# First residual rows completed in the mixing part, last normalisation in two VectorE operations

**Profiler page.** One profiled execution on the slowest core, in us unless ns is written; L12 is line 12 of the kernel. 1 busy time (PEld: TensorE's weight loads), 2 busy tenths in 40 slices (PEclk: granted clock), 3 DMA queues, 4 the chain that ended last, 5 costly groups with the idle time before them and its releaser, 6 DMA issues.

```text
span 1350.2 us, 26544 instructions; the slowest of 8 cores (1338.7 to 1350.2 us)
## 1 busy us (share of the span) xinstructions
PE 1146.5 (85%) x7999; PEld 621.4 (46%) x7999; DVE 797.4 (59%) x1674; ACT 574.9 (43%) x1188; POOL 436.1 (32%) x623
## 2 busy tenths in 40 slices
PE   2498979999984566299999977999999999899990
PEld 1255746655552332144544443555555555444440
DVE  0175747878873585123555564766666666177776
ACT  0165534546664222213354543655555555222222
POOL 2243553343433333044312110232231210175551
PEclk9798989999997677599999988999999999999995
DMA  9833391200002899899614242456464340423221
GB/s 133 124 55 67 103 176 48 69 26 17 15 25 51 137 182 154 128 174 146 134 63 106 68 122 47 48 69 88 63 79 48 32 48 1 136 83 121 94 102 54
DMA packets 143498, 116.02 MB, mean 86 GB/s; under 512 B 62678, under 2 KB 127618, under 8 KB 143298
## 3 DMA queue, kind: packets, MB, share of 16 engines
q0 software_dynamic: 104880, 56.02, 33.8%
q1 hardware_dynamic: 38482, 58.32, 13.7%
HBM read 140.04 MB, written 30.27 MB: 126 GB/s over the span
## 4 chain that ended last, share of the span: by engine, by line
PE 49%; DVE 4%; issue 2%; DMA 2%; ACT 1%; DVEq 0%; POOL 0%; ACTq 0%; POOLq 0%
PE psum L1614 23%; PE psum L1631 11%; PE psum L1517 7%; PE psum L1546 4%; PE psum L1529 2%; DMA arena<-wg 2%; PE psum L1534 1%; DVE arena L1802 1%; DVE arena L1864 0%; PE psum L1578 0%; DVE arena L1775 0%; ACT arena L1756 0%; DVE arena L1877 0%; PE psum L1556 0%; DVE arena L1785 0%
## 5 line engine op out<-in xcount | busy, mean ns | idle before, releaser
L1614 PE MATMUL psum<-arena 128*128 128x424 bf16 (+1 forms) x1760 | 316.9, 343 | 1.3 <-DVE arena L1830 0.7
L1614 PEld LDWEIGHTS psum<-arena 128*128 128x128 bf16 x1760 | 172.6, 98 | 145.4 <-issue 5.0
L624 PE MATMUL psum<-arena 128*128 128x512 bf16 (+3 forms) x952 | 201.4, 363 | 15.9 <-DMA arena<-wN 9.3
L1631 PE MATMUL psum<-arena 128*128 128x512 bf16 (+1 forms) x748 | 163.5, 381 | 3.8 <-DVE arena L1830 2.7
L793 ACT ACTIVATE arena<-psum,arena 128x256 bf16<-128x256 f32 (+1 forms) x320 | 115.9, 445 | 109.6 <-DVE arena L710 61.1
L577 POOL TENSOR_TENSOR arena<-arena 128x512 bf16<-128x512 f32 (+3 forms) x85 | 93.7, 1104 | 186.6 <-DVE arena L734 146.0
L624 PEld LDWEIGHTS psum<-arena 128*128 128x128 bf16 (+1 forms) x952 | 102.9, 118 | 88.0 <-issue 29.5
L1517 PE MATMUL psum<-arena 128*128 128x512 bf16 (+1 forms) x640 | 124.6, 349 | 20.8 <-PEq L922 19.2
L1843 DVE SCALAR_TENSOR_TENSOR arena<-arena 128x424 f32<-128x424 f32 (+1 forms) x110 | 70.9, 644 | 95.5 <-ACT arena L1739 84.1
L1768 DVE TENSOR_TENSOR arena<-psum,arena 128x512 f32<-128x512 f32 (+1 forms) x80 | 44.2, 592 | 125.3 <-PE psum L1529 112.5
L1631 PEld LDWEIGHTS psum<-arena 128*128 128x128 bf16 (+1 forms) x748 | 73.8, 99 | 92.8 <-issue 6.8
(11 more groups left out here) (203 smaller groups left out, 1720.9 us busy)
## 6 DMA issues: line engine op xcount, KB each, us to landing
arena<-cb POOLq DMA_DIRECT2D x64, 256.0 KB, 14.1
arena<-wup POOLq DMA_DIRECT2D x44, 256.0 KB, 5.3
arena<-xp SPq DMA_DIRECT2D x16, 512.0 KB, 3.8
z_scr<-arena SPq DMA_DIRECT2D x16, 512.0 KB, 2.7
arena<-z_scr SPq DMA_DIRECT2D x16, 512.0 KB, 3.7
y_p<-arena SPq DMA_DIRECT2D x16, 512.0 KB, 2.7
o_scr<-arena SPq DMA_DIRECT2D x48, 132.0 KB, 1.8
arena<-o_scr SPq DMA_DIRECT2D x16, 396.0 KB, 8.5
```

The source lines that it names most:

```text
L624: ins = pe.matmul(w_bank(key, nn, 0, 0, n), jb["x"](kc), jb["W"][:, kc, c0:c0 + nn], start=(kc == 0), stop=(kc == 7))
L1614: ins = pe.matmul(bank(PB[c % 4] + part, TT_), wu[j % 3][:, kc, part * 128:(part + 1) * 128], hT[:, kc, t0:t0 + TT_], start=(kc == 0), sto ...
L1631: ins = pe.matmul(bank(b0 + hf, 512, 0, 0, n), gT[:, j, s0:s0 + n], Wd[:, j, hf * 512:(hf + 1) * 512], start=(j == 0), stop=(j == NJ - 1))
```

**Old kernel.**

| what | value |
|---|---|
| time, median of 3 runs (lowest to highest) | 1353.12 us (1350.25 to 1354.01) |
| the profiled execution: its time, and its span on the slowest core | 1351.71 us, 1350.2 us |
| spans of the 8 cores | 1338.7 to 1350.2 us |
| TensorE busy, share of the span | 1146.5 us (85%) |
| VectorE | 797.4 us (59%) |
| ScalarE | 574.9 us (43%) |
| GpSimd | 436.1 us (32%) |
| TensorE busy by tenths in the last four fortieths of the span | 9, 9, 9, 0 |

**Task.**

```python
m = sigmoid(ga) * (oa @ w_br_a) + sigmoid(gb) * (ob @ w_br_b)
mix = m @ w_o
h = layernorm(ALPHA * x + mix, ln1_g, ln1_b)
u, v = split(h @ w_up)                      # 2 x 2816 columns
a = causal depthwise conv3(u)
f = (gelu(a) * v) @ w_down
y = layernorm(ALPHA * h + f, ln2_g, ln2_b)  # (z - mean) * rsqrt(var + eps) * g + b
```

**Change tried.** ScalarE writes the normalised row a second time in the mixing part, in float32 and in place of z; GpSimd, which has the gain and bias loaded into tiles that attention has left, multiplies and adds them there; and the completed row h goes to DRAM instead of z. The last stage reads h back, without ScalarE's and GpSimd's work on it. The last normalisation is written as ((z - mean) * g) * r + b, in two scalar_tensor_tensor operations of VectorE, with r the reciprocal of the square root; ScalarE keeps the square root alone.

```diff
+    ln_g = f32_at(K.OFF_OAT, 2 * NT).rearrange("p (c x) -> p c x", c=4)[:, :, 0:256]
+    ln_b = [f32_at(K.OFF_OBT, NT)...[:, :, 0:256], f32_at(K.OFF_QKV_END, 512)...]
 # sync
+            filled(sp, (0, 7, "rb"))
+            sp.wait_ge(p_pv, 1)
+            for c in range(4):
+                sp.dma_start(out=ln_g[:, c, :], in_=I["ln"][0:1, c * 256:(c + 1) * 256].partition_broadcast(128)).then_inc(d_lnb, 16)
+            for c in range(4):
+                sp.dma_start(out=ln_b[c // 2][:, c % 2, :], in_=I["ln"][1:2, ...].partition_broadcast(128)).then_inc(d_lnb, 16)
             for q, (_, s0, n) in enumerate(subs):
...
-                sp.wait_ge(v_z, 2 * q + 2)
-                sp.dma_start(out=z_scr[s0:s0 + n, :], in_=xs[q % NX][0:n, 0, :]).then_inc(d_z[q % NX], 16)
+                sp.wait_ge(o_h, 3 * q + 3)
+                sp.dma_start(out=h_scr[s0:s0 + n, :], in_=xs[q % NX][0:n, 0, :]).then_inc(d_z[q % NX], 16)
...
-                sp.dma_start(out=hb5[i % NH][0:n, 0, :], in_=z_scr[s0:s0 + n, :]).then_inc(d_hb[i % NH], 16)
+                sp.dma_start(out=hb5[i % NH][0:n, 0, :], in_=h_scr[s0:s0 + n, :]).then_inc(d_hb[i % NH], 16)
 # gpsimd
+            def affine(q):
+                n = subs[q][2]
+                rows = xs[q % NX][0:n, 0, :].rearrange("p (c x) -> p c x", c=4)
+                pool.wait_ge(a_hn, 2 * q + 2)
+                pool.tensor_tensor(out=rows, in0=rows, in1=ln_g[0:n, :, :], op=MUL).then_inc(o_h, 1)
+                pool.wait_ge(o_h, 3 * q + 1)
+                for hf in range(2):
+                    pool.tensor_tensor(out=rows[:, 2 * hf:2 * hf + 2, :], in0=rows[:, 2 * hf:2 * hf + 2, :], in1=ln_b[hf][0:n, :, :], op=ADD).then_inc(o_h, 1)
...   # in each slot, behind the sum of the two gates:
+                if sl["norm"] is not None:
+                    if sl["norm"] == 0:
+                        pool.wait_ge(d_lnb, 128)
+                    affine(sl["norm"])
...   # last stage
-                pool.wait_ge(a_h5, i + 1)
-                pool.tensor_tensor(out=t_, in0=t_, in1=lnb1[0:n, 0, :], op=MUL).then_inc(o_h5, 1)
-                pool.wait_ge(o_h5, 2 * i + 1)
-                pool.tensor_tensor(out=t_, in0=t_, in1=lnb1[0:n, 1, :], op=ADD).then_inc(o_h5, 1)
 # scalar, normalise(q)
                 act.activation(out=hb3[q % 2][0:n, 0, :], in_=zx[0:n, 0, :], func=AF.Identity, scale=rs[0:n, q, 0:1], bias=rs[0:n, q, 1:2]).then_inc(a_hn, 1)
+                act.activation(out=zx[0:n, 0, :], in_=zx[0:n, 0, :], func=AF.Identity, scale=rs[0:n, q, 0:1], bias=rs[0:n, q, 1:2]).then_inc(a_hn, 1)
 # scalar, last stage
-            for i in range(3):
-                residual_rows(i)
             for i, (_, s0, n) in enumerate(subs):
                 act.wait_ge(v_s5, 2 * i + 2)
                 act.activation(out=st5[0:n, 0, 14:15], in_=st5[0:n, 0, 13:14], func=AF.Sqrt, bias=EPS).then_inc(a_s5, 1)
-                act.wait_ge(v_r5, 2 * i + 2)
-                if i >= 2:
-                    act.wait_ge(d_y[i % 2], 16 * (i // 2))
-                act.activation(out=yb[i % 2][0:n, 0, :], in_=z5[0:n, 0, :], func=AF.Identity, scale=st5[0:n, 0, 14:15], bias=st5[0:n, 0, 15:16]).then_inc(a_y, 1)
-                if i + 3 < NSUB:
-                    residual_rows(i + 3)
 # vector, last stage
-                dve.wait_ge(o_h5, 2 * i + 2)
+                dve.wait_ge(d_hb[i % NH], 16 * (i // NH + 1))
...
+                dve.wait_ge(v_s5, 2 * i + 2)
+                if i >= 2:
+                    dve.wait_ge(d_y[i % 2], 16 * (i // 2))
+                dve.scalar_tensor_tensor(out=y, in0=z5[0:n, 0, :], scalar=st5[0:n, 0, 12:13], in1=lnb2[0:n, 0, :], op0=ALU.subtract, op1=MUL).then_inc(v_y, 1)
                 dve.wait_ge(a_s5, i + 1)
-                dve.reciprocal(out=st5[0:n, 0, 14:15], in_=st5[0:n, 0, 14:15]).then_inc(v_r5, 1)
-                dve.tensor_scalar(out=st5[0:n, 0, 15:16], in0=st5[0:n, 0, 12:13], scalar1=-1.0, scalar2=st5[0:n, 0, 14:15], op0=MUL, op1=MUL).then_inc(v_r5, 1)
-                dve.wait_ge(a_y, i + 1)
-                dve.tensor_tensor(out=y, in0=y, in1=lnb2[0:n, 0, :], op=MUL).then_inc(v_y, 1)
+                dve.reciprocal(out=st5[0:n, 0, 15:16], in_=st5[0:n, 0, 14:15]).then_inc(v_r5, 1)
                 dve.wait_ge(v_y, 2 * i + 1)
-                dve.tensor_tensor(out=y, in0=y, in1=lnb2[0:n, 1, :], op=ADD).then_inc(v_y, 1)
+                dve.wait_ge(v_r5, i + 1)
+                dve.scalar_tensor_tensor(out=y, in0=y, scalar=st5[0:n, 0, 15:16], in1=lnb2[0:n, 1, :], op0=MUL, op1=ADD).then_inc(v_y, 1)
```

More of the change, by code:

```diff
@@ L132, in build @@
     K.O = {n: nc.dram_tensor(n, s, F32, kind="ExternalOutput").ap() for n, s in OUT_SPECS}
-    K.z_scr = nc.dram_tensor("z_scr", [NT, D], F32).ap()
+    K.h_scr = nc.dram_tensor("h_scr", [NT, D], F32).ap()
     with ExitStack() as st:
@@ L156, in build @@
         K.OFF_P = A.off
+        K.OFF_OAT = (A.off + 63) // 64 * 64
         K.oaT = A.alloc([4, NT], BF16)
-        K.OFF_OBT = A.off
+        K.OFF_OBT = (A.off + 63) // 64 * 64
         K.obT = A.alloc([2, NT], BF16)
@@ L1233, in mix_ffn @@
     nc, A, I, O, bank, bank_bf, idb, ident = K.nc, K.A, K.I, K.O, K.bank, K.bank_bf, K.idb, K.ident
-    oaT, obT, z_scr, tiles = K.oaT, K.obT, K.z_scr, K.tiles
+    oaT, obT, h_scr, tiles = K.oaT, K.obT, K.h_scr, K.tiles
     A.at(0)
@@ L1281, in mix_ffn @@
     A.at(K.OFF_P2T)
-    lnb1 = A.alloc([2, D], F32)
     hb5_3 = A.alloc([1, D], F32)
@@ L1292, in mix_ffn @@
     assert A.off <= K.OFF_XT_END
+    f32_at = lambda off, n: K.arena_t[:, off // 2:off // 2 + 2 * n].bitcast(F32)
+    ln_g = f32_at(K.OFF_OAT, 2 * NT).rearrange("p (c x) -> p c x", c=4)[:, :, 0:256]
+    ln_b = [f32_at(K.OFF_OBT, NT).rearrange("p (c x) -> p c x", c=2)[:, :, 0:256], f32_at(K.OFF_QKV_END, 512).rearrange("p (c x) -> p c x", c=2)]
     wupv = I["wup"].rearrange("(kc p) n -> p kc n", p=128)
@@ L1342, in mix_ffn @@
     d_wg, d_wbr, d_wo = K.d_wg, K.d_wbr, K.d_wo
-    d_gc = K.sem("d_gc")
+    d_gc, d_lnb = K.sem("d_gc"), K.sem("d_lnb")
     d_xs = [K.sem("d_xs%d" % q) for q in range(NX)]
@@ L1359, in mix_ffn @@
     d_y = [K.sem("d_y%d" % q) for q in range(2)]
-    p_dn, a_h5, o_h5, v_z5, v_s5, a_s5, v_r5, a_y, v_y = (K.sem("p_dn"), K.sem("a_h5"), K.sem("o_h5"), K.sem("v_z5"), K.sem("v_s5"), K.sem("a_s5"),
-                                                          K.sem("v_r5"), K.sem("a_y"), K.sem("v_y"))
+    p_dn, o_h, v_z5, v_s5, a_s5, v_r5, v_y = (K.sem("p_dn"), K.sem("o_h"), K.sem("v_z5"), K.sem("v_s5"), K.sem("a_s5"),
+                                                          K.sem("v_r5"), K.sem("v_y"))
     def filled(e, key):
@@ L1392, in _ @@
                 sp.dma_start(out=xs[q][:, 0, :], in_=xrows(subs[q][1], 128)).then_inc(d_xs[q], 16)
+            filled(sp, (0, 7, "rb"))
[3 more added lines that the diff above has]
+            for c in range(4):
+                sp.dma_start(out=ln_b[c // 2][:, c % 2, :], in_=I["ln"][1:2, c * 256:(c + 1) * 256].partition_broadcast(128)).then_inc(d_lnb, 16)
             for q, (_, s0, n) in enumerate(subs):
@@ L1399, in _ @@
                     sp.dma_start(out=cb[:, 0, :], in_=I["convb"][:, :]).then_inc(d_cv, 16)
-                sp.wait_ge(v_z, 2 * q + 2)
-                sp.dma_start(out=z_scr[s0:s0 + n, :], in_=xs[q % NX][0:n, 0, :]).then_inc(d_z[q % NX], 16)
+                sp.wait_ge(o_h, 3 * q + 3)
+                sp.dma_start(out=h_scr[s0:s0 + n, :], in_=xs[q % NX][0:n, 0, :]).then_inc(d_z[q % NX], 16)
                 if q + NX < NSUB:
                     _, s1, n1 = subs[q + NX]
-                    sp.wait_ge(a_hn, q + 1)
                     sp.wait_ge(d_z[q % NX], 16 * (q // NX + 1))
@@ L1418, in _ @@
             sp.wait_ge(v_gm, NC)
-            for i in range(2):
-                sp.dma_start(out=lnb1[:, i, :], in_=I["ln"][i:i + 1, :].partition_broadcast(128)).then_inc(d_gc, 16)
             load_z(3)
@@ L1497, in _ @@
                             pool.tensor_copy(out=usts[:, j, :].rearrange("p (n r) -> p n r", r=2), in_=ues[:, :, 4:6]).then_inc(o_us, 1)
-            pool.wait_ge(d_gc, 48)
-            for i, (_, s0, n) in enumerate(subs):
-                t_ = hb5[i % NH][0:n, 0, :]
-                pool.wait_ge(a_h5, i + 1)
-                pool.tensor_tensor(out=t_, in0=t_, in1=lnb1[0:n, 0, :], op=MUL).then_inc(o_h5, 1)
-                pool.wait_ge(o_h5, 2 * i + 1)
-                pool.tensor_tensor(out=t_, in0=t_, in1=lnb1[0:n, 1, :], op=ADD).then_inc(o_h5, 1)
         @block.tensor
@@ L1551, in turn_h @@
                 n = subs[q][2]
-                pe.wait_ge(a_hn, q + 1)
+                pe.wait_ge(a_hn, 2 * q + 1)
                 if q >= 1:
@@ L1694, in gelu @@
                 act.activation(out=a0[c % 4][:, 0, 0:n], in_=a0[c % 4][:, 0, 0:n], func=AF.Gelu).then_inc(a_ge, 1)
[L1696 to L1699, removed]
             for s, sl in enumerate(slots):
@@ L1858, in _ @@
                 y = yb[i % 2][0:n, 0, :]
-                dve.wait_ge(o_h5, 2 * i + 2)
```

(17 more changed lines are left out.)

**After the run.** The edit saved 1.5% of the run time.

The changed kernel takes 1333.07 us (median; 1330.71 to 1337.11, 4 runs) against 1353.12 us (1350.25 to 1354.01): a ratio of 0.9853, 95% interval 0.982 to 0.9886, 20 us saved. The profiled execution took 1333.3 us; its slowest core, number 4, has a span of 1331.8 us, and the eight spans lie between 1319.5 and 1331.8.

The account below looks back on a forecast made before the run. The prediction took VectorE's lag behind TensorE to bound the last stage, with TensorE busy throughout the mixing part. 1353.1 us, less 21.8 at the end, plus 2 in the mixing part, gave 1333 us, range 1326 to 1342.

Parts of the forecast that it names:

- VectorE's second full pass: Last stage, pass over y (L1879): 3.0 us in the mean while GpSimd works, against 1.22 us when GpSimd has finished.
- GpSimd and ScalarE had to leave the stage: Last stage: without their row work VectorE needs about 6.0 us a block against TensorE's 9.6, so should keep up.
- The chain behind the last matmul: End of the last stage: 8.9 us remain after the last matmul instead of 30.7, a gain of 21.8.
- The cost in the mixing part: Mixing part: moved ScalarE and GpSimd passes make double-buffered gate sums late without stopping TensorE much; charged 2 us.
- The rival: Mixing part: GpSimd's queue delays gate sums and value loads, 2 us per block, 34 in all; kernel 1365 us; slower 0.03.

**Why the prediction was right, and which term was too small.**

The prediction said that VectorE runs behind TensorE in the last stage because GpSimd lengthens one of its passes, that without GpSimd and ScalarE's row passes there it would keep up, and that the moved work would cost 2 us in the mixing part. The main cause of the gain is indeed that VectorE no longer lags behind TensorE in the last stage. Before, 31.0 us passed on every core from the start of the last matmul to the end; after, 9.1 us. 19.9 us of this 21.9 is the lag, and 2.0 the shorter chain behind the last block: with only GpSimd's two passes of that stage cut to one column, ScalarE's passes and every wait kept, 11.1 us remained.

- That VectorE's second full pass was long because GpSimd worked beside it was right. With GpSimd cut to one column the pass fell from 3.01 to 1.225 us in the mean.
- That GpSimd and ScalarE had to leave the stage was more than was needed. Either half of the change removes the lag alone: with the rows completed in the mixing part and the old normalisation, 11.1 us remained, and with the old rows and the two-operation normalisation, 9.1 us, though there the second pass still took 3.04 us beside GpSimd. What decides is whether a block costs VectorE more or less than TensorE's 9.5 us (from one wait for TensorE to the next in the changed kernel, 1304.09 to 1313.58): 9.94 us before (1303.31 to 1313.25), 7.9 us with either half, about 6 with both. The gains of the halves do not add: 19.9 and 22.0 us at the end apart, 21.9 together.
- That the second pass, by running long, was what put VectorE behind is only part of it, and the prediction did not see the rest: VectorE starts the stage late. At 9.94 us against 9.5 a block, 17 blocks would put it behind by about 7 us (an estimate from these two numbers), not by 19.9. The timeline of before at the start of the last stage (start, length, engine, line, operation, count, in brackets the idle time before and what ended it; L1631 is the down-projection, L1747 the copies of the convolution state, L1699 ScalarE's normalisation of the residual rows, L1503 and L1505 GpSimd's gain and bias, L1864 VectorE's residual sum):

```profile
1152.09 11.06 PE L1631 MATMUL psum<-arena 128*128 128x512 bf16 x44 [2.73 <-DVE arena L1830]
...
1175.57 0.84 ACT L1747 COPY arena<-psum 32x512 f32<-32x512 f32 x2 [0.35 <-PE psum L1663]
1176.32 3.50 ACT L1699 ACTIVATE arena<-arena 128x1024 f32<-128x1024 f32 x3
...
1177.70 2.36 POOL L1503 TENSOR_TENSOR arena<-arena 128x1024 f32<-128x1024 f32 x1 [28.53 <-ACT arena L1699]
...
1182.73 1.28 DVE L1864 SCALAR_TENSOR_TENSOR arena<-arena,psum 128x512 f32<-128x512 f32 x2 [30.18 <-POOL arena L1505]
```

  TensorE has the first block done at 1163.15, but ScalarE normalises the first rows at 1176.32 only, behind the copies of the convolution state in its queue, and VectorE begins at 1182.73, 19.6 us late. (All of the 30.2 us of idle time that the page before put down to GpSimd ahead of the residual sum is this one wait.) At 9.94 us a block it can't make that up; at 7.9 us it does (with the two-operation normalisation alone VectorE also starts 19.6 us late, at 1179.33, and waits for TensorE again from 1287.61 on). The long pass kept the lag alive rather than made it. In the whole change, and with the rows completed in the mixing part alone, the late start is gone as well (in the changed kernel VectorE begins at 1166.83, as the first block ends). No run keeps the long pass and removes only the late start.
- The chain behind the last matmul was put at 8.9 us from the matmul's end and is 8.7: the terms (two passes of 1.3, measured 1.28; the store 3.3) were right.
- The cost in the mixing part, charged with 2 us because the double-buffered gate sums would be late "without stopping TensorE much", is the term that was too small: it measured 5.1 us. Beside the full tiles the reason held: the output projections there take 158.9 us before and after, although GpSimd's busy time went from 3.5 to 11.7 us in 20. But the term was worked out at the rate of those tiles only. Beside and behind the 64-token tile a block (two half output projections) takes about 9 us instead of the 13.4 beside the last full tile, and ten halves there went from 44.1 to 49.0 us. With GpSimd's gain and bias cut to single columns they took 46.7, with ScalarE's second pass cut to one column 46.6, with both 44.7: each is about half of the loss. GpSimd's half stands at the end, where the output projection of the 64-token block waits 3.4 us for the last gate sum, which is queued behind 4.9 us of gain and bias; ScalarE's stands mostly ahead of it, where its second pass delays the next gate's sigmoids (VectorE waits 3.5 us for them instead of 2.4).
- The rival (GpSimd's queue delays every one of the 17 blocks by 2 us, 34 in all) did not come true: the whole cost is 5.1 us. TensorE waited for gate sums twice only beside the short tile (on core 3, 4.8 us in all), and 3.4 of that is the wait just named.

21.9 - 5.1 leaves 16.8 us of the 20 measured, so by its two terms the kernel would take 1336 us; that the time fell on the 1333 of the forecast is luck. The mean of the core spans fell by 18.6 (1344.8 to 1326.1): 1.2 of the rest is an earlier first gate matmul (565.3 to 564.1) and 0.5 the way from there to the first output projection, both ahead of the work that was added. I take them, and what separates the slowest core from the mean, as scatter between executions: in the profiled execution of the kernel with the rows completed in the mixing part alone, whose work up to there is that of the changed kernel, the first gate matmul starts at 561.9 in the mean. No run settles it.

The two-operation normalisation alone, with nothing moved, took 1329.27 us (ratio 0.9833, interval 0.9814 to 0.9853), no slower than the whole change (0.982 to 0.9886): its end is as short, 9.06 us, and it doesn't pay the 5 us of the mixing part. The intervals overlap, so the times alone don't separate the two. In the traces, one execution of each, the mean spans are 1321.1 and 1326.1 us, and the output projections, 204.5 against 210.0 us, make up the difference; by that it is the better of the two.

**What to carry to other kernels.**

Where one engine feeds another through a few buffers, compare what a block costs each: as long as the follower costs more, a late start is carried to the end, and once it costs less by enough to work the lag off in the blocks there are (here 1.6 us a block against 19.6 us, 12 to 13 of the 17 blocks), further relief brings only the last block's chain. Ask also when the follower can start: a lag need not come from its pace. So look for the smallest change that takes it below, and test the halves of a change apart. When work is moved into the slack of an earlier stage, cost it against the shortest slot there, not the usual one, and by its place in each in-order queue.

**What the runs showed of the hardware.**

In these timelines GpSimd's and VectorE's operations with two inputs from the arena (which lies in SBUF, the on-chip memory) do not slow each other gradually: one seems to wait for the other to end. One block of the kernel before, in its timeline:

```profile
1299.95 2.35 POOL L1503 TENSOR_TENSOR arena<-arena 128x1024 f32<-128x1024 f32 x1 [4.29 <-ACT arena L1699]
1300.11 3.27 DVE L1879 TENSOR_TENSOR arena<-arena 128x1024 f32<-128x1024 f32 x1
1302.45 3.15 POOL L1505 TENSOR_TENSOR arena<-arena 128x1024 f32<-128x1024 f32 x1
```

GpSimd's multiplication and VectorE's addition start together; VectorE's ends 1.08 us after GpSimd's (1302.30 to 1303.38), not far from the 1.23 us it takes alone, and GpSimd's addition, begun meanwhile, then needs 2.2 us more (to 1305.60), close to the 2.35 of the multiplication. With GpSimd on one column the wait shows the other way round, in this timeline:

```profile
1250.61 0.19 POOL L1503 TENSOR_TENSOR arena<-arena 128x1 f32<-128x1 f32 x1 [6.60 <-ACT arena L1699]
1250.77 1.23 DVE L1879 TENSOR_TENSOR arena<-arena 128x1024 f32<-128x1024 f32 x1
1250.95 1.10 POOL L1505 TENSOR_TENSOR arena<-arena 128x1 f32<-128x1 f32 x1
```

An operation on one column takes 0.19 us, and 1.10 us beside VectorE's pass, until just after that pass ends. VectorE's residual halves, which take one input from PSUM, ran beside GpSimd at 0.68 us, as without it. The Trainium skill, GPSIMD Engine Reference, section Specifications, says that GpSimd shares its SBUF interfaces with VectorE and that there is contention with VectorE instructions that have two SBUF inputs. The 3.01 us against 1.225 agree with it, and the waits above show its form here.
